# A relative position bias added by VectorE instead of by a product with a flip

## The edit

The store now writes every row of 512 values 128 times, at a step of 513 elements, so the DRAM tensor grows from 512 to 128 x 513 elements a head. The strip is read at a step of 512 and has its rows in query order. TensorE no longer multiplies by `flip` (the second layer keeps its product with `flip_bf` and the mask). VectorE adds the strip to the scores as it reads them from PSUM, writes the sums to `prob` in SBUF, and reduces them from there; ScalarE reads them from `prob`. The rows that are masked in a strip are now the first 64. The waits for the strips move from TensorE to VectorE, and the expert chunk that overwrites the strip waits for the maxima and no longer for the scores. A semaphore `biased` orders the sums before the reductions.

```diff
@@ -86,6 +86,7 @@
 RING = 16
 PIECES = N_E - 5
 REL_W = 256
+EXT_ROW = P * 513
 
 
 def is_key(kind, tile):
...
@@ -219,7 +220,7 @@
         rel_rows = probT[:].rearrange("p a b c -> p (a b c)")
         strip = more_raw[:].rearrange("p (h w) -> p h w", h=8)
         mem = prob[:].rearrange("p a b c -> p (a b c)").rearrange("p (b d) -> p b d", b=TB)
-        ext = nc.dram_tensor("ext", (3, 12, 512), F32)
+        ext = nc.dram_tensor("ext", (2 * 12, EXT_ROW), F32)
 
 
         raw_loaded = [sem(f"raw_loaded{i}") for i in range(RAW)]
...
@@ -391,13 +393,15 @@
             def store_rows(n, heads):
 
                 sp.wait_ge(ext_copied, n + 1)
-                sp.dma_start(ext[n, 0:heads, :], row_by_distance(heads)).then_inc(ext_stored, 16)
+                dst = bass.AP(ext, n * 12 * EXT_ROW, [[EXT_ROW, heads], [513, P], [1, 512]])
+                src = row_by_distance(heads).unsqueeze(1).to_broadcast([heads, P, 512])
+                sp.dma_start(dst, src).then_inc(ext_stored, 16)
                 sp.wait_ge(ext_stored, 16 * (n + 1))
 
             def load_strips(n, dst, h0, heads):
 
                 for h in range(heads):
-                    src = bass.AP(ext, (n * 12 + h0 + h) * 512, [[1, P], [1, REL_W]])
+                    src = bass.AP(ext, (n * 12 + h0 + h) * EXT_ROW + P - 1, [[512, P], [1, REL_W]])
                     sp.dma_start(dst[:, h, :], src).then_inc(strip_loaded, 16)
 
             tok = lambda t: t.rearrange("(b p) d -> p b d", p=P)
...
@@ -482,7 +486,7 @@
             for j in range(4):
                 sp.wait_ge(lo_made, MOE_C0 - RAW + j + 1)
                 expert_chunk("gate_up", 0, j, j)
-            sp.wait_ge(scored, u_moba + 4)
+            sp.wait_ge(max_made, u_moba + 4)
             expert_chunk("gate_up", 0, 4, 4)
             sp.wait_ge(o_made, u_moba + 4)
             sp.dma_start(masks[:], a["c_masks"]).then_inc(moe_loaded, 16)
...
@@ -579,9 +583,9 @@
 
             pool.wait_ge(strip_loaded, 16 * 8)
             pool.wait_ge(mask_made, 3)
-            pool.memset(strip[64:P, :, 192:REL_W], NEG).then_inc(strip_ready, 1)
+            pool.memset(strip[0:64, :, 192:REL_W], NEG).then_inc(strip_ready, 1)
             pool.wait_ge(strip_loaded, 16 * 12)
-            pool.memset(strip_b[64:P, :, 192:REL_W], NEG).then_inc(strip_ready, 1)
+            pool.memset(strip_b[0:64, :, 192:REL_W], NEG).then_inc(strip_ready, 1)
             pool.wait_ge(strip_ready, 2)
             pool.wait_ge(gcol_turned, 1)
             pool.tensor_scalar(grow[:], ident[:], ALPHA, None, ALU.mult).then_inc(scale_made, 1)
...
@@ -709,7 +713,10 @@
                     g, u, p = groups[n], u0 + n, (u0 + n) % 2
                     sc.wait_ge(max_made, u + 1)
                     for h in range(4):
-                        src = ps[:, 2 * p + h % 2, (h // 2) * S:(h // 2) * S + g["nk"] * P]
+                        if g["bias"] and not g["diff"]:
+                            src = prob[:, p, h, 0:g["nk"] * P]
+                        else:
+                            src = ps[:, 2 * p + h % 2, (h // 2) * S:(h // 2) * S + g["nk"] * P]
                         ins = sc.activation(prob[:, p, h, 0:g["nk"] * P], src, ACT.Exp, bias=soft[:, p, h:h + 1],
                                             accum_out=soft[:, p, 4 + h:5 + h])
                     ins.then_inc(prob_made, 1)
...
@@ -1069,8 +1076,28 @@
                     s = ps[:, 2 * p:2 * p + 2, :].rearrange("p a (c k) -> p c a k", c=2)
                     if u >= 2:
                         ve.wait_ge(probT_turned, u - 1)
-                    for c in range(2):
-                        ins = ve.tensor_reduce(soft[:, p, 2 * c:2 * c + 2], s[:, c, :, 0:g["nk"] * P], AX.X, ALU.max, negate=True)
+                    nk = g["nk"] * P
+                    if g["bias"] and not g["diff"]:
+
+                        if u0 == u_moba:
+                            ve.wait_ge(strip_loaded, 16 * 20)
+                        else:
+                            ve.wait_ge(strip_ready, g["bias"][0] // 8 + 1)
+                        m0 = P if g["b"] == 0 else 0
+                        for c in range(2):
+                            h0 = g["bias"][0] + 2 * c
+                            rows = strip[:, h0:h0 + 2, m0:m0 + nk] if h0 < 8 else strip_b[:, h0 - 8:h0 - 6, m0:m0 + nk]
+                            ve.tensor_tensor(prob[:, p, 2 * c:2 * c + 2, 0:nk], s[:, c, :, 0:nk], rows,
+                                             ALU.add).then_inc(biased, 1)
+                            biased_no[0] += 1
+                        for c in range(2):
+                            ve.wait_ge(biased, biased_no[0] - 1 + c)
+                            ins = ve.tensor_reduce(soft[:, p, 2 * c:2 * c + 2], prob[:, p, 2 * c:2 * c + 2, 0:nk], AX.X,
+                                                   ALU.max, negate=True)
+                    else:
+                        for c in range(2):
+                            ins = ve.tensor_reduce(soft[:, p, 2 * c:2 * c + 2], s[:, c, :, 0:nk], AX.X, ALU.max,
+                                                   negate=True)
                     ins.then_inc(max_made, 1)
 
                 def follow(n):
...
@@ -1557,14 +1584,10 @@
                     g, u, p = groups[n], u0 + n, (u0 + n) % 2
                     if n >= 2:
                         pe.wait_ge(prob_made, u - 1)
-                    if kind == "moba":
-                        pe.wait_ge(strip_loaded, 16 * 20)
-                    elif n >= 2:
+                    if n >= 2 and kind != "moba":
                         pe.wait_ge(tiles_copied, 16 * (w + 1))
-                        if kind == "rel":
-                            pe.wait_ge(strip_ready, g["bias"][0] // 8 + 1)
-                        else:
-                            pe.wait_ge(mask_made, 3)
+                    if g["diff"]:
+                        pe.wait_ge(mask_made, 3)
                     q0 = g["b"] * P
                     nk = g["nk"] * P
                     at = lambda h: ps[:, 2 * p + h % 2, (h // 2) * S:(h // 2) * S + nk]
...
@@ -1573,16 +1596,11 @@
                             qt, kt, half = g["qk"][h]
                             rows = slice(0, P) if half is None else slice(half * HD, (half + 1) * HD)
                             ins = pe.matmul(at(h), qkT[rows, qt, q0:q0 + P], qkT[rows, kt, 0:nk], start=True,
-                                            stop=not g["bias"])
+                                            stop=not g["diff"])
                         for h in pair:
-                            if g["bias"]:
-                                h0, _ = g["bias"]
+                            if g["diff"]:
                                 m0 = P if g["b"] == 0 else 0
-                                if kind == "diff":
-                                    ins = pe.matmul(at(h), flip_bf[:], chunk_mask[:, m0:m0 + nk], start=False, stop=True)
-                                else:
-                                    row = strip[:, h0 + h, m0:m0 + nk] if h0 < 8 else strip_b[:, h, m0:m0 + nk]
-                                    ins = pe.matmul(at(h), flip[:], row, start=False, stop=True)
+                                ins = pe.matmul(at(h), flip_bf[:], chunk_mask[:, m0:m0 + nk], start=False, stop=True)
                     ins.then_inc(scored, 1)
 
                 def values(n):
```

More of the change, by code:

```diff
@@ L250, in build @@
             sem("mixed"), sem("probT_turned"), sem("probT_made"), sem("pv_done"), sem("o_made"))
+        biased = sem("biased")
         sub_step, sub_ms, sub_std, sub_normed = sem("sub_step"), sem("sub_ms"), sem("sub_std"), sem("sub_normed")
@@ L992, in heads @@
                 return t.rearrange("p (h d) -> p h d", h=n)
-            head_steps = [0]
+            head_steps, biased_no = [0], [0]
             def head_norms(i, n):
```

## The program it belongs to

```python
# layer 0: chunked attention; 4 chunks of 64 queries, keys up to the query's own chunk
bias = rel_bias[:, jnp.clip(rel, -REL_CLIP, REL_CLIP) + REL_CLIP]   # rel = query - key
s = jnp.einsum('bqhd,bkhd->bhqk', qc, kc) * scale + bias
s = jnp.where(valid, s, NEG_INF)
p = jax.nn.softmax(s, axis=-1)
out = jnp.einsum('bhqk,bkhd->bqhd', p, vc)
...
# third layer: one block of 256 keys for 256 queries
s_own = jnp.einsum('bhqd,bhjd->bhqj', qc, ko) * scale + rel_t[:, t5_bucket(rel_own)]
s_own = jnp.where(rel_own >= 0, s_own, -jnp.inf)
```

## The kernel as it stood

| what | before |
|---|---|
| measured time, median of 3 | 2216.98 us (2214.02 to 2217.81) |
| profiled execution, its time and span | 2217.56 us, 2215.7 us |
| TensorE, VectorE, ScalarE busy | 93%, 38%, 31% of the span |
| mean granted TensorE clock | 0.981 of full speed |
| DMA, mean over the span | 273 GB/s, 604.24 MB |
| cut of a chunk: ScalarE L598, then VectorE L902 | 1.9 us, 2.3 us |
| chain that ended last | TensorE 56%, DMA 31%, ScalarE 5%, VectorE 5% |

### Profiler output for the unedited kernel

One profiled execution on the slowest core, in us unless ns is written; L12 is line 12 of the kernel. 1 busy time (PEld: TensorE's weight loads), 2 busy tenths in 40 slices (PEclk: granted clock), 3 DMA queues, 4 the chain that ended last, 5 costly groups with the idle time before them and its releaser, 6 DMA issues.

```text
span 2215.7 us, 27945 instructions
## 1 busy us (share of the span) xinstructions
PE 2056.3 (93%) x11973; PEld 1376.6 (62%) x11973; DVE 838.5 (38%) x973; ACT 693.9 (31%) x917; POOL 35.1 (2%) x27
## 2 busy tenths in 40 slices
PE   7999999999999997999999999998999988898886
PEld 6998777899899875899977544433333333333322
DVE  5555645555555577555543411111111111111112
ACT  5444564544644555434334211110110100010101
POOL 6000000000000000000000000000000000000000
PEclk9999999999999997999999899999999999999998
DMA  8554606555455541455463699999999999999995
GB/s 278 191 191 150 209 11 209 166 192 180 154 187 184 176 146 58 129 190 176 133 229 141 273 402 421 421 421 421 421 422 421 421 421 421 420 422 421 421 421 236
DMA packets 192470, 604.24 MB, mean 273 GB/s; under 512 B 12276, under 2 KB 105408, under 8 KB 143124
## 3 DMA queue, kind: packets, MB, share of 16 engines
q1 hardware_dynamic: 192372, 602.83, 71.6%
HBM read 601.70 MB, written 1.09 MB: 272 GB/s over the span
## 4 chain that ended last, share of the span: by engine, by line
PE 56%; DMA 31%; ACT 5%; DVE 5%; issue 1%; SPq 1%; DVEq 0%; ACTq 0%
DMA sb_w_free<-in_moe_w_gate_up 16%; PE ps L1441 14%; PE ps L1442 14%; PE ps L1443 14%; DMA sb_nat<-in_moe_w_gate_up 7%; DMA sb_raw<-in_moe_w_gate_up 7%; PE ps L1799 7%; PE ps L1808 2%; PE ps L1615 1%; ACT sb_prob L713 1%; ACT sb_w_hi L598 1%; SPq L469 1%; DVE sb_w_lo L902 1%; DVE sb_soft L1073 1%; PE ps L1461 1%
## 5 line engine op out<-in xcount | busy, mean ns | idle before, releaser
L902 DVE TENSOR_TENSOR sb_w_lo<-sb_raw,sb_w_hi 128x2048 fp32r<-128x2048 f32 x180 | 416.4, 2317 | 367.0 <-ACT sb_w_hi L598 366.7
L598 ACT ACTIVATE sb_w_hi<-sb_raw 128x2048 fp32r<-128x2048 f32 x180 | 344.0, 1914 | 292.3 <-PE ps L1443 281.5
L1441 PE MATMUL ps<-sb_xT_hi,sb_w_hi 128*128 128x256 f32 x1408 | 397.2, 282 | 6.9 <-DVE sb_xT_lo L923 6.9
L1443 PE MATMUL ps<-sb_xT_hi,sb_w_lo 128*128 128x256 f32 x1408 | 396.2, 281 | 0.0
L1442 PE MATMUL ps<-sb_xT_lo,sb_w_hi 128*128 128x256 f32 x1408 | 396.2, 281 | 0.0
L1441 PEld LDWEIGHTS ps<-sb_xT_hi,sb_w_hi 128*128 128x128 f32 x1408 | 265.9, 189 | 9.4 <-issue 4.5
L1442 PEld LDWEIGHTS ps<-sb_xT_lo,sb_w_hi 128*128 128x128 f32 x1408 | 266.0, 189 | 1.6
L1443 PEld LDWEIGHTS ps<-sb_xT_hi,sb_w_lo 128*128 128x128 f32 x1408 | 266.0, 189 | 0.0
L1799 PE MATMUL ps<-sb_raw,sb_xs 128*64 128x512 f32 x792 | 184.1, 598 | 17.4 <-DMA sb_raw<-in_moe_w_gate_up 17.1
L1799 PE MATMUL ps<-sb_w_free,sb_xs 128*64 128x512 f32 x744 | 174.2, 599 | 19.3 <-DMA sb_w_free<-in_moe_w_gate_up 19.2
L1441 PE MATMUL ps<-sb_w_hi,sb_xT_hi 128*128 128x512 f32 x384 | 154.3, 402 | 9.2 <-DVE sb_xT_lo L923 4.7
(11 more groups left out here) (249 smaller groups left out, 2260.7 us busy)
## 6 DMA issues: line engine op xcount, KB each, us to landing
sb_raw<-in_moe_w_gate_up SPq DMA_DIRECT2D x99, 1024.0 KB, 26.5
sb_w_free<-in_moe_w_gate_up SPq DMA_DIRECT2D x93, 1024.0 KB, 26.7
sb_w_free<-in_moe_w_down SPq DMA_DIRECT2D x51, 1024.0 KB, 26.9
sb_raw<-in_moe_w_down SPq DMA_DIRECT2D x45, 1024.0 KB, 26.5
sb_raw<-in_ffn_w_gate SPq DMA_DIRECT2D x44, 1024.0 KB, 5.3
sb_raw<-in_ffn_w_up SPq DMA_DIRECT2D x44, 1024.0 KB, 5.3
sb_raw<-in_ffn_w_down SPq DMA_DIRECT2D x44, 1024.0 KB, 4.9
sb_late_raw<-in_moe_w_gate_up SPq DMA_DIRECT2D x32, 1024.0 KB, 26.6
```

The source lines that it names most:

```text
L598: sc.activation(w_hi[:, c % CUT, :], raw[:, c % RAW, :], ACT.Copy).then_inc(hi_made, 1)
L902: ve.tensor_tensor(w_lo[:, c % CUT, :], raw[:, c % RAW, :], w_hi[:, c % CUT, :].bitcast(F32), ALU.subtract).then_inc(lo_made, 1)
L1441: pe.matmul(o, l_hi, r_hi, start=start, stop=False)
L1443: return pe.matmul(o, l_lo, r_hi, start=False, stop=stop)
```

## On the chip

Slower: a run takes 3.5% more time than it did.

| what | before | after |
|---|---|---|
| measured time, median | 2215.97 us | 2295.77 us (2287.28 to 2298.69) |
| ratio, 95% interval | | 1.0352 (1.0329 to 1.0376) |
| span of the profiled execution | 2215.7 us | 2296.9 us |
| TensorE, VectorE, ScalarE busy | 93%, 38%, 31% | 90%, 37%, 30% |
| mean granted TensorE clock | 0.981 | 0.960 |

The account below looks back on a forecast made before the run. It took TensorE to bound the input projections where the change acts, and the weight stream the second half. From 2217 us, less 6 won in attention, plus 57 of stalls, it reached 2268 us, range 2208 to 2286.

Parts of the forecast that it names:

- 57 us of stalls by the two long stores: TensorE in two input projections waits for the fifth weight chunk, fetched behind each store: 28 and 29 us, 57 together.
- 6 us won in the attention: Over ten attention groups, removing the flip products saves 6 us, including about 1.8 us at the last layer's opening products.
- The stores' time, estimated at 40 us: Each store of 128 copies per row, 3.1 and 2.1 MB from twelve and eight partitions, takes 40 us, a middle value.
- full throughput: Lower bound for the two stores: all DMA engines together move 421 GB/s, giving 7.5 and 5 us.
- equal share for each partition: Upper bound for the two stores: a partition gives only its share of 421 GB/s, 3.3 GB/s, so both take 80 us.
- strips and fifth chunk: In the queue behind each store: 3.6 us for eight strip loads, then 5.3 us for the weight chunk.
- VectorE's additional work at 1.4 us a wide group: In attention, VectorE adds the strip first, about 0.7 us for 512 columns, giving back some 1.4 us of 2.3.
- 2.3 us of products: In a wide attention group, TensorE's removed flip products: two batches of four at 1.13 us each.
- The rival of the forecast: Stores at full rate, 10 us each; chunks land just before needed; about 2211 us. Chance of faster by over 0.2%: 0.22.

## Looking back

### Why the prediction was wrong

The forecast was 2268 us (2208 to 2286): 57 us of stalls by the two long stores, less 6 us won in the attention. It took 2295.77 us, outside the range on the slow side. The direction and the mechanism of the stalls were right. The stalls were sized too small (57 us for 71), the lower clock behind them was left out, and the attention, priced as a gain of 6 us, was a loss of 4.

**The main cause is the store of 128 copies of each bias row.** With the old kernel and this store alone, the time was 2293.2 us against 2216.8, that is 76.4 of the 80 us. With the rest of the change and one copy of each row it was 2220.8 us, so the two parts add up to the whole (76.4 and 4.0 for 79.8). SyncE waits for each store's end before it fetches the strips and the next weights; these two waits were 43.7 and 44.5 us, and TensorE stood still for 35.1 and 35.9 us when the four chunks fetched ahead of the store were used up.

**The stores' time, estimated at 40 us, was 45.** From issue to end the two stores took 44.6 and 45.3 us. The estimate was a middle, rounded down, between full throughput (7.5 and 5 us) and an equal share for each partition (80 us); neither bound describes what happened, and that the middle came so near was luck. The trace shows 74 GB/s out of twelve partitions and 48 GB/s out of eight, both about 24.5 GB/s for four neighbours. That the place counts was shown by moving the twelve rows four partitions apart, with the same bytes and the same addresses in DRAM: the first store's wait fell from 43.7 to 24.3 us and the kernel's time to 2276.6 us. The Trainium skill, "SBUF — State Buffer", the section "Door 1: The DMA port swizzle", has partitions 0 to 3 on one port at a measured 27.6 GB/s, and the next four on another. The trace agrees in kind and lies a tenth lower.

**The stalls, forecast at 28 and 29 us, were 35.1 and 35.9.** The stores, 44.6 and 45.3 us for 40, gave 4.6 and 5.3 of the differences of 7. The rest is what comes behind them: for strips and fifth chunk I had 8.9 us (3.6 for the issues, 5.3 for a chunk alone), but from the end of the store to the cut of that chunk it took 11.0 us the first time (276.6 to 287.64) and 11.6 the second (1202.3 to 1213.86). The 5.3 us were the landing time of other chunks, with no strip loads just ahead; here the fifth chunk landed 7.2 us after its issue, and 8.1 us in the kernel before.

**The lower clock behind a stall was left out.** In the 6 us around the restart the granted clock was 0.50 (1.2 GHz) where before it was 1.00. Measured between the same two cuts of chunks, the first projection took 38.1 us longer than before for a stall of 35.1, and the third layer's 38.5 for 35.9: 5.6 us more than standing still. With the stores alone it was 3.0 and 1.7 us. That these are the clock's fits (TensorE worked 3.98 us at half speed in those 6 us), but no run took the clock apart from the rest. With this, the 14 us of longer stalls and the 10 us between a gain of 6 and a loss of 4, the 28 us between forecast and measurement are accounted for to within 2.

**The gain of 6 us in the attention was a loss of about 4.** This is the step that failed in kind. I priced VectorE's additional work at 1.4 us a wide group and set it against 2.3 us of products, as if both lay in one line, and counted ten groups from a wide one, though five of the ten are narrow. With VectorE's addition, one copy of each row and the products put back (overwritten, so that only their time counts), the kernel took 2231.9 us, 15 above before; without them it took 2222.0 on the same chip, 5.4 above before. The removal saves some 10 us and the new work costs some 15 (10 to 17 by the interval of its ratio, 1.0045 to 1.0078). In the traces 11.0 of these 15, and 10.2 for the removal, lie in the two attentions. Another 1.6 us come right behind the third layer's, with the products and without them, at a granted clock of 0.79 for 1.00.

VectorE's time for a wide group rose from 1.30 to 2.49 us, 1.2 more and thus less than I had assumed. But in six of the ten groups that time was hidden behind TensorE before, and I had counted only the difference within one group. In the chain that ends last, VectorE's steps before the exponentials rose from 3.4 to 8.9 us in the first attention (0.77 and two of 1.30; now 1.43 and three of 2.49) and from 1.3 to 5.0 us in the third layer's. Of these 9.2 us, 4.2 are longer steps that had been visible before, and 5.0 are the steps of two wide groups that had been hidden. With each of the two come its exponentials, 1.67 us. The chain has the same steps with the products put back and without them. Together they are 12.5 us, somewhat more than the 11.0 by which the two attentions grew.

**The rival of the forecast did not come true.** It had twelve and eight engines carry the stores at full rate in 10 us each. They took over four times as long. The chance of 0.22 that I gave to a faster kernel rested on that.

### What to carry to other kernels

Before a small tensor is written many times over to DRAM, look at how many partitions it comes from, and which: here twelve neighbours gave 74 GB/s and eight gave 48, where the queue carries 421 GB/s of weights. A wait in a queue that also fetches weights hands that time to TensorE as soon as the chunks fetched ahead are used up. When work moves from the engine that leads to one that follows, don't subtract one duration from another: ask which steps were hidden before, and follow the new chain from group to group, since a step that becomes visible costs its whole length.

### What was not expected of the hardware

The rate of a store was set by the place of its source: 3.1 MB from partitions 0 to 11 held the queue for 43.7 us, and from partitions 0, 4, 8 to 44 for 24.3 us, that is 129 GB/s (3.15 MB in 24.3 us) instead of 72 (in 43.7 us). At 24.5 GB/s for each group of four neighbours, twelve groups with one row each would need an estimated 11 us, and an estimated 21 us if some of the groups share a limit two by two. The Trainium skill, "SBUF — State Buffer", the section "Door 1: The DMA port swizzle", has partitions 32 apart on the same port, so that 0 and 32, 4 and 36, 8 and 40, 12 and 44 go together. The measured 24.3 us lie nearer to that, but no run tried the pairs apart. Nor was the rate even: in slices of 2 us it went from 71 to 224 GB/s, which one fixed rate for each port leaves open. Rows spread over all 128 partitions were not tried.

The granted clock fell with the removed products, from 0.93 in 50 us of the first attention to 0.83 with one copy of each row, and to 0.67 in the whole change's trace (329 to 380 us). Putting the products back brought it to 0.90 and still made the kernel 9.8 us slower. A higher granted clock was here no sign of a faster kernel.

What stays open is how the 15 us of new work divide: only their sum was measured, and the division above is read from the chain. ScalarE's reading from SBUF seems to be a small part of it, as its four exponentials of a wide group took 1.67 us for 1.56.
